# Order of the first loads, zero products between them, and a reordered second step in a gated linear-attention trunk

**Trace summary.** One profiled execution on the slowest core, in us unless ns is written; L12 is line 12 of the kernel. 1 busy time (PEld: TensorE's weight loads), 2 busy tenths in 40 slices (PEclk: granted clock), 3 DMA queues, 4 the chain that ended last, 5 costly groups with the idle time before them and its releaser, 6 DMA issues.

```text
span 842.9 us, 18224 instructions; the slowest of 8 cores (838.1 to 842.9 us)
## 1 busy us (share of the span) xinstructions
PE 791.3 (94%) x5646; PEld 474.8 (56%) x5716; DVE 483.4 (57%) x917; ACT 429.6 (51%) x734; POOL 411.1 (49%) x430
## 2 busy tenths in 40 slices
PE   3988999999999999999999999989999999999991
PEld 0556656657666657656656656545555555554440
DVE  2445667677677768678768678632122112215998
ACT  1546567567567567577557567333111111114674
POOL 5233675672766673676663676461221222112554
PEclk9999999999999999999999999999999999999996
DMA  9947485534555635435731336852517221011763
GB/s 122 162 80 105 62 158 114 120 95 102 112 128 114 138 77 107 114 96 120 164 69 63 91 89 120 174 140 75 100 30 122 51 51 51 1 51 51 258 226 147
DMA packets 51964, 89.49 MB, mean 106 GB/s; under 512 B 29296, under 2 KB 34432, under 8 KB 50720
## 3 DMA queue, kind: packets, MB, share of 16 engines
q1 hardware_dynamic: 41872, 58.88, 25.3%
q0 software_dynamic: 10000, 29.45, 22.6%
HBM read 85.18 MB, written 26.28 MB: 132 GB/s over the span
## 4 chain that ended last, share of the span: by engine, by line
PE 83%; issue 4%; ACT 4%; DVE 4%; DMA 3%; POOL 1%; DVEq 0%; ACTq 0%; SPq 0%; POOLq 0%
PE PS L708 31%; PE PS L881 25%; PE PS L721 11%; PE PS L943 2%; DVE xtp L1469 2%; DMA wu<-wp 2%; PE PS L773 2%; PE PS L776 2%; PE PS L734 1%; ACT scr L1192 1%; PE PS L809 1%; DMA S<-s 1%; ACT g L989 1%; ACT xn L1205 1%; PE PS L811 1%
## 5 line engine op out<-in xcount | busy, mean ns | idle before, releaser
L708 PE MATMUL PS<-xT,wu 128*128 128x512 bf16 x908 | 214.8, 381 | 5.7 <-DMA wu<-wp 2.8
L708 PEld LDWEIGHTS PS<-xT,wu 128*128 128x128 bf16 x944 | 89.0, 98 | 96.0 <-issue 6.8
L465 POOL TENSOR_TENSOR mT<-m,thb 128x413 bf16<-128x413 f32 (+1 forms) x40 | 42.2, 1056 | 161.1 <-DVE thb L1436 161.1
L881 PE MATMUL PS<-xT,wu 128*128 128x413 bf16 (+1 forms) x640 | 118.9, 338 | 0.6 <-DVE so L1400 0.6
L881 PE MATMUL PS<-onT,wu 128*128 128x413 bf16 (+1 forms) x640 | 118.8, 338 | 0.0
L1430 DVE SCALAR_TENSOR_TENSOR m<-tha,PS 128x413 f32<-128x413 bf16 (+1 forms) x40 | 23.4, 585 | 135.4 <-PE PS L881 130.5
L536 POOL CAST S0b<-S 128x1024 bf16<-128x1024 f32 x32 | 34.2, 1067 | 126.4 <-DVE S L1392 66.2
L721 PE MATMUL PS<-wu,xT 128*128 128x256 bf16 x768 | 90.4, 274 | 3.1 <-ACT g L996 2.5
L881 PEld LDWEIGHTS PS<-xT,wu 128*128 128x128 bf16 x640 | 62.3, 98 | 49.8 <-issue 0.8
L881 PEld LDWEIGHTS PS<-onT,wu 128*128 128x128 bf16 x640 | 62.2, 98 | 48.8
L1160 ACT ACTIVATE tha<-PS 128x413 bf16<-128x413 f32 (+1 forms) x40 | 20.7, 516 | 134.6 <-PE PS L881 134.6
(11 more groups left out here) (158 smaller groups left out, 1271.1 us busy)
## 6 DMA issues: line engine op xcount, KB each, us to landing
S<-s SPq DMA_DIRECT2D x32, 512.0 KB, 6.4
s<-S SPq DMA_DIRECT2D x32, 512.0 KB, 4.1
wu<-wp POOLq DMA_DIRECT2D x20, 512.0 KB, 10.5
wu<-fw POOLq DMA_DIRECT2D x8, 1024.0 KB, 10.3
xtp<-xtok SPq DMA_DIRECT2D x16, 512.0 KB, 4.2
y<-xn SPq DMA_DIRECT2D x16, 512.0 KB, 2.9
onT<-wp POOLq DMA_DIRECT2D x7, 512.0 KB, 14.2
xT<-xb POOLq DMA_DIRECT2D x3, 1024.0 KB, 14.6
```

Of the source, the lines that this page charges most:

```text
L465: e.tensor_tensor(mT[:, dc, t0:t0 + n], m1[k % 2][:, 0:n], thb[k % 2][:, 0:n], op=ALU.add).then_inc(mt_pool.s, mt_pool.up(k))
L708: mm = e.matmul(bank[:], lhsT=wslot(st.p, piece)[:, col:col + 128], rhs=xT[:, c, X0 + st.t0:X0 + st.t0 + BLK], start=(c == 0), stop=(c == 7))
L881: mm = e.matmul(bank[:, 0:n], lhsT=wu[:, 2 * (dc % 3) + q // 2, w0:w0 + 128], rhs=rhs, start=(c == 0), stop=(c == 7))
```

**Timings so far.**

| | before |
|---|---|
| time, median of 3 runs | 844.79 us |
| profiled execution | 844.89 us, span 842.9 us |
| spans of the 8 cores | 838.1 to 842.9 us |
| TensorE busy | 791.3 us, 94% of the span |
| VectorE, ScalarE, GpSimd busy | 57%, 51%, 49% |
| mean granted TensorE clock, core 4 | 0.988 |
| chain that ended last, by engine | PE 83%, issue 4%, ACT 4%, DVE 4%, DMA 3% |

**Reference program.**

```python
h = einsum('btd,de->bte', x, w_in)
gq, gk, gv, gr, ga, hq, hf, hi, hr, mg_a, mg_b = split(h)
log_alpha = log_sigmoid(ga @ w_gate_lr + b_gate_lr) / 16
o_a, s_gla_new = chunked(gq * 128**-0.5, gk, gv, log_alpha, s_gla)
o_a = rmsnorm(o_a) * silu(gr)
f = lb + (1 - lb) * sigmoid(hf)
o_b, s_hgrn_new = chunked(silu(hq), (1 - lb) * sigmoid(-hf), hi, log(f), s_hgrn)
o_b = rmsnorm(o_b) * silu(hr)
y = (sigmoid(mg_a) * (o_a @ w_a) + sigmoid(mg_b) * (o_b @ w_b)) @ w_out
out = layernorm(2**0.25 * x + y)
```

**Modification.** GpSimd issues WQ and everything behind it only once the second half of WF has landed, after its constants; `xs` goes behind block 1, and block 1 comes in four transfers with four semaphores. TensorE multiplies zeros (from `gaT`, zeroed first thing by VectorE) into a PSUM bank of the output, 16 products at the start and 4, 6, 6 and 6 behind the pairs of real ones. Step 1 computes both halves of f side by side as the pieces come, and takes its remaining work in another order. Block 3 of x is loaded in step 1.

```diff
--- before.py
+++ after.py
@@ -219,7 +219,8 @@
     ld_c = sig("ld_c")
     ld_lbp, ld_wga, ld_wlr, ld_gc = sig("ld_lbp"), sig("ld_wga"), sig("ld_wlr"), sig("ld_gc")
     ld_x0 = [sig(f"ld_x0_{j}") for j in range(4)]
-    ld_x = [None] + [sig(f"ld_x{b}") for b in range(1, 4)] + [sig("ld_xs")]
+    ld_x1 = [sig(f"ld_x1_{j}") for j in range(4)]
+    ld_x = [None, None] + [sig(f"ld_x{b}") for b in range(2, 4)] + [sig("ld_xs")]
     ld_w = [sig(f"ld_w{j}") for j in range(7)]
     ld_wf = [sig(f"ld_wf{j}") for j in range(2)]
     ld_S0 = [sig(f"ld_S0{x}") for x in range(2)]
@@ -361,11 +362,6 @@
             if j < 2:
                 e.dma_start(out=wu[:, 0, j * 1024:(j + 1) * 1024], in_=wp_d[0, WF, :, j * 1024:(j + 1) * 1024]).then_inc(
                     ld_wf[j].s, ld_wf[j].up(by=16))
-        e.dma_start(out=wga[:, 0:128], in_=wga_d).then_inc(ld_wga.s, ld_wga.up(by=16))
-        e.wait_ge(const_dve.s, const_dve.at("wlr"))
-        e.dma_start(out=wlr[0:16, :], in_=wlr_d).then_inc(ld_wlr.s, ld_wlr.up(by=16))
-        e.dma_start(out=xs[:].rearrange("p c t -> p (c t)"), in_=xs_d).then_inc(ld_x[4].s, ld_x[4].up(by=16))
-        pool_weights(e, 0, WQ)
         e.memset(ident_f[:], 1.0).then_inc(const_pool.s, const_pool.up("i1"))
         e.memset(U1[:], 1.0).then_inc(const_pool.s, const_pool.up("u1"))
         e.memset(msk[:], 1.0).then_inc(const_pool.s, const_pool.up("m1"))
@@ -378,9 +374,18 @@
                         base=0, channel_multiplier=-1).then_inc(const_pool.s, const_pool.up("U1"))
         e.wait_ge(const_pool.s, const_pool.at("m1"))
         e.memset(msk[:, :, 0:1], 0.0).then_inc(const_pool.s, const_pool.up("msk"))
+        e.wait_ge(ld_wf[1].s, ld_wf[1].at())
+        pool_weights(e, 0, WQ)
+        e.dma_start(out=wga[:, 0:128], in_=wga_d).then_inc(ld_wga.s, ld_wga.up(by=16))
+        e.wait_ge(const_dve.s, const_dve.at("wlr"))
+        e.dma_start(out=wlr[0:16, :], in_=wlr_d).then_inc(ld_wlr.s, ld_wlr.up(by=16))
         for j in (WV, WGV, WGQK):
             pool_weights(e, 0, j)
-        pool_x(e, 1)
+        for j in range(4):
+            e.dma_start(out=xT[:, 2 * j:2 * j + 2, X0 + BLK:X0 + 2 * BLK],
+                        in_=xb_d[1, :, j * 1024:(j + 1) * 1024].rearrange("p (c t) -> p c t", c=2)).then_inc(
+                ld_x1[j].s, ld_x1[j].up(by=16))
+        e.dma_start(out=xs[:].rearrange("p c t -> p (c t)"), in_=xs_d).then_inc(ld_x[4].s, ld_x[4].up(by=16))
         pool_weights(e, 0, WR)
         pool_weights(e, 0, WGR)
         for i in range(NSTEP):
@@ -392,8 +397,6 @@
                     pool_conv(e, steps[i - 1], h)
             if i == 1:
                 pool_x(e, 2)
-            elif i == 2:
-                pool_x(e, 3)
             if st.b == 1 and st.p < 3:
                 if st.p > 0:
                     e.wait_ge(fill_done.s, fill_done.at("Gr", i - 2, 1))
@@ -428,6 +431,8 @@
             pool_ebl(e, st, 1)
             pool_qe(e, st, 1)
             pool_ebl(e, st, 2)
+            if i == 1:
+                pool_x(e, 3)
             if i > 0:
                 for o in range(4):
                     pool_on(e, steps[i - 1], o)
@@ -568,23 +573,26 @@
 
     def pe_step(e, st, p):
         i = st.i
-        if st.p == 0 and st.b > 0:
+        if st.p == 0 and st.b > 1:
             e.wait_ge(ld_x[st.b].s, ld_x[st.b].at())
         if i == 0:
-            pe_first(e, st)
+            e.wait_ge(const_dve.s, const_dve.at("gaT"))
+            pe_warm(e, 16)
+            pe_first(e, st, (4, 6, 6, 6))
             pe_fm(e, st, "q", 0)
             pe_ga(e, 0)
         elif i == 1:
-            pe_fm(e, st, "f", 0)
-            pe_fm(e, st, "f", 1)
+            pe_first(e, st, (0, 0, 0, 0))
             pe_scores(e, p, 0)
+            pe_fm(e, st, "q", 0)
+            pe_scores(e, p, 1)
+            pe_ga(e, 1)
             pe_fm(e, p, "Hr", 0)
-            pe_scores(e, p, 1)
-            pe_fm(e, st, "q", 0)
             pe_update(e, p, 0)
-            pe_ga(e, 1)
+            pe_scores(e, p, 2)
             pe_update(e, p, 1)
-            pe_scores(e, p, 2)
+            pe_fm(e, p, "Hr", 1)
+            pe_update(e, p, 2)
         else:
             pe_fm(e, st, "f", 0)
             if p is not None:
@@ -602,9 +610,8 @@
                 pe_ga(e, st.b)
         if p is not None:
             pe_output(e, p, 0)
-            pe_fm(e, p, "Hr", 1)
-            if i == 1:
-                pe_update(e, p, 2)
+            if i != 1:
+                pe_fm(e, p, "Hr", 1)
             pe_output(e, p, 1)
         pe_fm(e, st, "q", 1)
         if p is not None:
@@ -672,20 +679,29 @@
         if st.b == 0 and (j != WF or st.p > 0):
             e.wait_ge(ld_w[j].s, ld_w[j].at(st.p))
 
-    def pe_first(e, st):
-
-        banks = [pe_bank(e, ("f", 0, h), gate_act, 0, h, "tanh") for h in range(2)]
+    def pe_warm(e, n):
+
+        for _ in range(n):
+            e.matmul(PS[:, RING, :], lhsT=gaT[:, 0:128], rhs=gaT[:, 0:BLK], start=True, stop=True)
+
+    def pe_first(e, st, warm):
+
+        i, t0 = st.i, X0 + st.t0
+        banks = [pe_bank(e, ("f", i, h), gate_act, i, h, "tanh") for h in range(2)]
         for c in range(8):
             if c % 2 == 0:
-                e.wait_ge(ld_x0[c // 2].s, ld_x0[c // 2].at())
-            if c % 4 == 0:
+                ld = (ld_x0, ld_x1)[i][c // 2]
+                e.wait_ge(ld.s, ld.at())
+            if i == 0 and c % 4 == 0:
                 e.wait_ge(ld_wf[c // 4].s, ld_wf[c // 4].at())
             for h in range(2):
                 col = c * 256 + h * 128
-                mm = e.matmul(banks[h], lhsT=wu[:, 0, col:col + 128], rhs=xT[:, c, X0:X0 + BLK], start=(c == 0),
+                mm = e.matmul(banks[h], lhsT=wu[:, 0, col:col + 128], rhs=xT[:, c, t0:t0 + BLK], start=(c == 0),
                               stop=(c == 7))
                 if c == 7:
-                    mm.then_inc(fill_done.s, fill_done.up("f", 0, h))
+                    mm.then_inc(fill_done.s, fill_done.up("f", i, h))
+            if c % 2 == 1:
+                pe_warm(e, warm[c // 2])
 
     def pe_fm(e, st, name, h):
 
@@ -959,11 +975,13 @@
         i = st.i
         act_tanh(e, st, 0)
         act_tanh(e, st, 1)
-        if p is not None:
+        if p is not None and i > 1:
             act_silu_r(e, p, 0)
         act_silu_q(e, st, 0)
         if st.p == 0:
             act_ga(e, st.b)
+        if i == 1:
+            act_silu_r(e, p, 0)
         if p is not None:
             act_square(e, p, 0)
             act_silu_r(e, p, 1)
@@ -1207,6 +1225,7 @@
 
 
     def dve_program(e):
+        e.memset(gaT[:], 0.0).then_inc(const_dve.s, const_dve.up("gaT"))
         e.memset(eps_t, EPS).then_inc(const_dve.s, const_dve.up("eps"))
         e.memset(zero, 0.0).then_inc(const_dve.s, const_dve.up("zero"))
         e.memset(one_t, 1.0).then_inc(const_dve.s, const_dve.up("one"))
@@ -1225,7 +1244,6 @@
             const_dve.s, const_dve.up("lb"))
         e.wait_ge(ld_c.s, ld_c.at())
         e.tensor_scalar(negb, negb, -1.0, None, op0=ALU.mult).then_inc(const_dve.s, const_dve.up("negb"))
-        e.memset(gaT[:], 0.0).then_inc(const_dve.s, const_dve.up("gaT"))
         for x in range(2):
             e.memset(s_v[x][:], 0.0).then_inc(const_dve.s, const_dve.up("sv", x))
             e.memset(kmask[x][:], 0.0).then_inc(const_dve.s, const_dve.up("km", x))
```

**Predicted.** The prediction took TensorE at the start to be bound by what lands, with transfers near saturation. Its terms, 2.5 + 1.5 - 0.3 = 3.7 us, rounded up to 3.8 us, gave 841.0 us, range 838.5 to 844.0 us.

**After the run.** The kernel now needs 0.88% more time.

The changed kernel takes 853.34 us (median of 4 runs), beside 845.52 us for the kernel before on the same chip. The ratio is 1.0088, 95% interval 1.0064 to 1.0112. One of the four executions took 915.15 us, with a granted clock of 0.89 to 0.95 on six of its cores, and the ratio leaves it out. So the changed kernel is slower by 0.9%, about 7.5 us, where 3.8 us less was forecast.

A forecast was written before the change was run, and what follows sets the result against it.

The forecast's parts named there:

- an earlier WQ: Start, products of q: with later weights held back, WQ lands at 20 to 21 us instead of 23.11, 2.5 us earlier.
- a kept clock: Start, eight products of q: if the zeros keep the clock up, 1.89 us instead of 3.39, returning 1.5 us.
- block 1 of x: Step 1: with everything 4 us earlier its landing would bind, but in pieces only the last quarter does; 0.3 us off.
- the new order: Step 1: attacks waits of 1.27 and 0.76 us on converted states, but puts output 1 directly behind output 0; counted as nothing.
- the start's gain to stay: After the start: TensorE is 94% busy, so what is won at the start stays.
- later pieces take rate from earlier ones: Start: transfers near saturation (171 and 172 GB/s), so holding back later weights leaves the rate to x and WF.
- f's last product: Start: the last f products must come about 2 us sooner too, which the same rule gives.
- strongest way to the other side: Queues drain, block 1 and WR land 4 us later, step 1 waits 2 us, new order adds 1: 847.5 us; slower 0.09.
- The zeros, counted as lying in waits: Start: the zero products lie in TensorE's waits and cost at most some tenths of a microsecond.

**Why the prediction was wrong.**

The prediction was a gain of 3.8 us, to 841.0 us, from an earlier WQ (2.5 us) and a kept clock (1.5 us), less 0.3 us for block 1 of x, with nothing for the new order (3.7 us, rounded up). Measured was a loss of 7.5 us. It went to the wrong side, and two parts of the change made the loss, of about the same size: the load of block 3 of x, moved beside the transposes that TensorE waits for, and GpSimd's wait for WF. With the first undone the ratio to before fell from 1.0088 to 1.0047, and with both undone to 1.0000.

The load of block 3, which no term of the sum had. GpSimd now issues it near 82 us, beside the transposes of step 1's keys, and TensorE needs those for the state updates of step 2. They land after 9.7 us (median of the three on the slowest core) instead of 2.4 us on the slowest core before (3.3 us on the same core before), and TensorE waits up to 5.8 us. With only this load put back to step 2 the changed kernel took 849.1 us instead of 853.3 us, with a ratio to before of 1.0047 instead of 1.0088. With only this load moved in the kernel before, that took 851.7 us, 6 us more than its 845.7 us. The prediction took the start's gain to stay because TensorE is busy for 94% of the span, and that step failed: a busy share says nothing of a transfer that nobody waited for only because it was alone. The Trainium skill, "DMA: Bandwidth & Descriptors", section "Queues, rings and completion order", says that each transfer engine takes turns between the queues with work, a packet at a time. The trace agrees: the three transposes are 1632 packets on SyncE's queue and the load 1040 on GpSimd's. The first transpose landed before the load's bytes began to move, which leaves 1088 packets beside the 1040, and they end close together: the second transpose at about 92.5 us, the load at 93.2 and the third transpose at 93.5 us.

The wait for WF. The prediction held that later pieces take rate from earlier ones, so holding them back would bring WQ 2.5 us sooner. WQ's products started at 21.6 us instead of 23.0 us (medians of the eight cores), 1.4 us sooner, and f's last product, forecast 2 us sooner, 0.9 us. No run shows the wait to have a part in that. In the four traces that share this start, the changed kernel's among them, WQ's products began at 21.4 to 22.5 us; with the wait taken out they began at 22.0 us, and in the kernel before with the wait alone at 24.2 us. What the wait did is let the transfers run low. On core 5 the second half of WF landed only when GpSimd had waited 8.5 us, at 15.7 us, and from 14 to 18 us the core moved 52 to 103 GB/s, where it moved 147 to 176 GB/s before. Block 1 and WR, the last of the start's loads, came later for it. The prediction named this as its strongest way to the other side, with 847.5 us (its 2 and 1 us on top of 844.8 us add up to 847.8 us), and gave it too little weight. With block 3 back in step 2, taking the wait out brought the kernel from 849.1 to 844.4 us, and the ratio to before from 1.0047 to 1.0000. The wait alone in the kernel before cost 1.5 us (ratio 1.0017).

The zeros, counted as lying in waits at some tenths of a microsecond. Six of them take 1.3 us at the full clock. On all eight cores the fourth pair of f started directly behind the six of the third pair, with x already there, and on four cores q started directly behind, or within 0.3 us of, the six of the fourth pair, without a wait for WQ. So part of the time won went into them. No run leaves the zeros out, so what they cost and what they bring is not measured apart.

Block 1 of x. The term was 0.3 us, on the argument that with four pieces only the last quarter binds. It is the last quarter that binds, but it costs 0.2 to 1.2 us in the changed kernel, and 1.0 to 6.2 us on six cores of the run with block 3 put back. This term was mis-sized because the later landing, a result of the wait, wasn't in it: with the wait taken out as well, and block 1 still in four pieces, no core waited for block 1.

The clock. This step was right for q: its eight products took 1.89 us on all eight cores, instead of 3.39 us on the slowest core before, and from 20 to 30 us the granted clock was 1.00 on core 5, where it was 0.80 on the same core before, one part of that stretch at 1.2 GHz. That is about 1.7 us by the start of Hv, and with the 1.4 us by which q starts sooner it is why Hv starts 3.1 us earlier (medians of the eight cores).

The new order of step 1, taken as nothing. With block 3 back and without the wait, step 1's first scores start 2.8 us earlier than in the kernel before (median 41.3 against 44.1 us) but its sample products, those for the decode tokens, only 1.0 us (60.8 against 61.8 us). The two waits on states that GpSimd converts, 1.3 and 0.8 us, shrink to at most 0.4 us, and a wait of 2.3 us for the masked scores comes instead. It stands in front of the second half of Hr, which takes the PSUM bank of the second scores. Those were ready at 42.8 us on the slowest core, but VectorE masks them at 48.8 us, behind the states of the first update. The eight products behind that gap take 3.46 us there instead of 1.89 us; over the eight cores they take 1.89 to 3.53 us. That is 1.8 us of the start's gain spent in step 1. Whether the old order would keep it without the wait was not tried; with the wait in place the old order was 4.4 us slower, and TensorE waited 1.2 to 3.6 us for WR, which it needs sooner in that order, on all eight cores.

What was won and not seen. In the kernel with both causes undone the median core ends after 839.8 us where before it was 840.6 us, but the slowest core at 842.9 us where it was 842.6 us (medians over the executions on the same chip that the ratio compares). In its trace the cores differ by the clock. Two have their first Hv at 28.2 and 28.7 us, 0.8 us and more behind the other six: in spite of the zeros, f's products fell to the lower clock there after waits of 2.5 and 2.3 us for x, while the other six kept the full clock after waits of 2.0 to 2.9 us. Two others kept the full clock behind the gap in step 1, and they end at 836.4 and 836.8 us, among the first three. Why the slowest core, first at Hv with 27.0 us, ended at 843.1 us is not shown beyond that. The metric is the slowest core, and there the rest of the change, the zeros, the pieces and the new order, is worth nothing that the interval of 0.15% either way lets one see.

**What to carry to other kernels.**

When a load is moved, list the short transfers in flight at its new place and who waits for them; a latency of 2.4 us that was hidden becomes 9.7 us beside a 1 MB load. Issuing bulk loads late to favour the first ones cost what the transfers lost while they ran low, and the last of the loads paid it, so follow the last load's landing to its reader before counting a gain at the head. Zero products that keep the clock up take time of their own as soon as real work is ready behind them. Read more than the slowest core when a change shifts transfers, since their spread over the cores decides the metric.

**What the runs showed of the hardware that was not expected.**

A DMA transpose of a 128x512 bf16 tile lands in 2.4 to 2.5 us on quiet transfer engines, in 5.8 to 10.5 us beside GpSimd's casting load of block 3 (the second and third transpose on the eight cores of the changed kernel), and the transposes of step 0 in 13.9 to 17.3 us on three cores of the changed kernel with block 3 put back, beside several such loads. In the kernel before those took 2.9 to 7.0 us.

The same loads on eight cores running the same program came to their first scores up to 9 us apart in the changed kernel with block 3 put back (at 41.0 and 50.1 us), where in the kernel before it was 2.8 us (42.5 to 45.2 us). GpSimd's wait for WF ended between 14.6 and 16.5 us there, and the two cores on which it ended first, at 14.6 us, were the two with the shortest spans, 840.3 and 840.8 us beside 850.7 us for the longest.

A gap of TensorE can cost more than itself. After the 5.80 us wait of the kernel after, the granted clock from 90 to 95 us is 0.69, and eight products take 3.10 us instead of 1.89 (the window's row on core 5: length, busy and count of five engines, granted clock, DMA share, GB/s):

```profile
90.00:95.00 5.00, 2.48 (x9) 1.15 (x10) 1.39 (x4) 0.00 (x0) 1.72 (x3) 0.69 0.66 108
```

But equal gaps did not cost the same. In the changed kernel with block 3 put back and without GpSimd's wait, each core had a gap of 2.3 us in step 1; on two cores the eight products behind it kept the full clock, on the other six they took 2.5 to 3.5 us (core 5, then core 6):

```profile
50.11 1.89 PE L723 MATMUL PS<-xT,wu 128*128 128x512 bf16 x8 [2.26 <-DVE ATb L1319]
49.62 3.46 PE L723 MATMUL PS<-xT,wu 128*128 128x512 bf16 x8 [2.27 <-DVE ATb L1319]
```
